# Engine reassignment and finer hand-offs in a two-block transformer kernel: keys and bonus on VectorE, expert flushes, split attention maxima, row products, final norm

**Profile.** One profiled execution on the slowest core, in us unless ns is written; L12 is line 12 of the kernel. 1 busy time (PEld: TensorE's weight loads), 2 busy tenths in 40 slices (PEclk: granted clock), 3 DMA queues, 4 the chain that ended last, 5 costly groups with the idle time before them and its releaser, 6 DMA issues.

```text
span 1546.6 us, 27104 instructions
## 1 busy us (share of the span) xinstructions
PE 1482.4 (96%) x9143; PEld 1309.8 (85%) x9143; DVE 1173.4 (76%) x1813; ACT 814.3 (53%) x1303; POOL 59.0 (4%) x65
## 2 busy tenths in 40 slices
PE   7999899999999999999998999999999999999997
PEld 6889688988898978888897988888888887888886
DVE  5956867988898977777668687777877765687775
ACT  6525656777777754344546643444434346554342
POOL 1320000000000000000002000000000000000000
PEclk9999999999999999999999999999999999999999
DMA  7312244999799966555432565564655642455651
GB/s 275 123 62 89 82 157 152 354 334 350 281 354 337 350 212 227 187 184 199 150 137 82 178 204 181 187 202 155 210 181 188 198 128 95 147 182 189 198 181 69
DMA packets 82150, 299.69 MB, mean 194 GB/s; under 512 B 9278, under 2 KB 9406, under 8 KB 81952
## 3 DMA queue, kind: packets, MB, share of 16 engines
q1 hardware_dynamic: 79632, 289.97, 55.1%
q0 software_dynamic: 2160, 8.66, 1.7%
q10 hardware_dynamic: 288, 0.12, 0.0%
HBM read 297.59 MB, written 1.11 MB: 193 GB/s over the span
## 4 chain that ended last, share of the span: by engine, by line
PE 86%; DVE 7%; ACT 4%; issue 1%; DMA 0%; POOL 0%; DVEq 0%; SPq 0%; POOLq 0%; ACTq 0%
PE ps L2172 19%; PE ps L1881 15%; PE ps L1882 15%; PE ps L1883 15%; PE ps L2170 11%; PE ps L2169 3%; DVE w_lo L1148 2%; PE ps L1887 2%; ACT w_hi L659 1%; PE ps L2090 1%; PE ps L2058 1%; PE ps L1894 1%; DVE xT L1208 1%; ACT xT L761 1%; PE ps L2395 1%
## 5 line engine op out<-in xcount | busy, mean ns | idle before, releaser
L1148 DVE TENSOR_TENSOR w_lo<-raw,w_hi 128x1024 fp32r<-128x1024 f32 x549 | 654.5, 1222 | 176.1 <-ACT w_hi L659 173.6
L659 ACT ACTIVATE w_hi<-raw 128x1024 fp32r<-128x1024 f32 x549 | 550.0, 1054 | 294.3 <-PE ps L1883 251.5
L2172 PE MATMUL ps<-xT,w_hi 128*128 128x512 f32 x1232 | 439.0, 396 | 0.0
L2170 PE MATMUL ps<-xT,w_lo 128*128 128x256 f32 x1408 | 364.7, 279 | 0.0
L2170 PEld LDWEIGHTS ps<-xT,w_lo 128*128 128x128 f32 x1408 | 265.3, 188 | 14.3
L2172 PEld LDWEIGHTS ps<-xT,w_hi 128*128 128x128 f32 x1232 | 231.2, 188 | 47.5
L1881 PE MATMUL ps<-w_hi,xT 128*128 128x256 f32 (+3 forms) x848 | 259.6, 306 | 8.9 <-DVE w_lo L1148 6.4
L1883 PE MATMUL ps<-w_hi,xT 128*128 128x256 f32 (+3 forms) x848 | 250.0, 295 | 0.0
L1882 PE MATMUL ps<-w_lo,xT 128*128 128x256 f32 (+3 forms) x848 | 249.9, 295 | 0.0
L1881 PE MATMUL ps<-w_hi,h_hi 128*128 128x512 f32 x480 | 188.2, 392 | 4.7 <-DVE h_lo L1402 4.7
L1882 PE MATMUL ps<-w_lo,h_hi 128*128 128x512 f32 x480 | 187.5, 391 | 0.0
(11 more groups left out here) (346 smaller groups left out, 1601.0 us busy)
## 6 DMA issues: line engine op xcount, KB each, us to landing
raw<-in_wstream SPq DMA_DIRECT2D x549, 512.0 KB, 4.6
arena<-bias_rows POOLq DMA_DIRECT2D x2, 2048.0 KB, 13.4
const<-in_const POOLq DMA_DIRECT2D x1, 1112.0 KB, 7.7
x_res<-in_x SPq DMA_DIRECT2D x2, 512.0 KB, 4.3
arena<-in_mem POOLq DMA_DIRECT2D x1, 1024.0 KB, 6.8
out<-arena SPq DMA_DIRECT2D x2, 512.0 KB, 2.6
smallw<-in_smallw POOLq DMA_DIRECT2D x1, 768.0 KB, 4.5
prow<-in_prow POOLq DMA_DIRECT2D x1, 512.0 KB, 5.2
```

The source lines that it names most:

```text
L659: nc.scalar.activation(w_hi[:, slot, lo:hi], raw[:, slot, lo:hi], ACT.Copy).then_inc(S_(f"hi_{part_}"), 1)
L1148: tt(w_lo[:, slot, lo:hi], raw[:, slot, lo:hi], w_hi[:, slot, lo:hi].bitcast(F32), ALU.subtract).then_inc(S_(f"lo_{part_}"), 1)
L2170: low = mm(bank[:, 0:S], w_lo[:, s, c:c + P], xT_hi[:, k, :], start=False, stop=False)
L2172: last = mm(bank, w_hi[:, s, c:c + P], both, start=False, stop=k == KD - 1)
```

**Timings so far.**

- median of 3 runs: 1552.57 us (1551.86 to 1556.23)
- profiled execution, own time: 1548.43 us
- profiled execution, span: 1546.6 us
- TensorE (PE) busy: 1482.4 us, 96%
- TensorE weight loads (PEld): 1309.8 us, 85%
- VectorE (DVE) busy: 1173.4 us, 76%
- ScalarE (ACT) busy: 814.3 us, 53%
- GpSimd (POOL) busy: 59.0 us, 4%
- chain of waits that ended last: PE 86%, DVE 7%, ACT 4%, issue 1%
- mean granted TensorE clock: 0.99

**Computes.**

```python
def second_block(x, norm_g, final_g, ...):
    h = x
    for layer in range(DEPTH_2):
        g = norm_g[layer]
        h = h + 0.5 * swiglu(rmsnorm(h, g[0]), ffn_w1[layer, 0], ffn_w3[layer, 0], ffn_w2[layer, 0])
        u = rmsnorm(h, g[1])
        i = layer // 2
        if layer % 2 == 0:
            mix = hybrid_ab_mixer(u, rel_bias_table, hyb_w_in[i], ...)
        else:
            mix = swa_sink_mixer(u, rel_bias_table, swa_w_in[i], ...)
        h = h + mix
        h = h + 0.5 * swiglu(rmsnorm(h, g[2]), ffn_w1[layer, 1], ffn_w3[layer, 1], ffn_w2[layer, 1])
    return rmsnorm(h, final_g)
...
def reference(...):
    x = first_block(x, mem, positions, attn_norm, w_in, ...)
    return second_block(x, norm_g_2, final_g_2, rel_bias_table_2, ...)
```

**Modification.** Five parts. (1) In the recurrent stage the keys `kp` and the bonus products `rw_rk` move from GpSimd to VectorE in fused instructions; the sums for the norm of the keys are taken at step 11 instead of 14, and the first side projection stands ahead of the products that use the inverse norm; ScalarE's evacuations of the turned tiles stand between split pieces. (2) In the experts, evacuation and low part of a group's result go by halves, three quarters of the second gather stand ahead of the flush's product, and the scatter of groups 0 to 2 for the first tokens stands ahead of the last one. (3) In both woven attentions of the second block maxima and evacuations stand between or ahead of split pieces. (4) The products that spread the inverse root over a row (`rstd_rows`) stand inside a projection slot. (5) The final norm works per half and per token tile, with a square root on ScalarE and a reciprocal on VectorE; one quarter of the output is made by GpSimd and ScalarE. The residual adds after a feed-forward wait per half.

```diff
@@ sync and gpsimd @@
-                sp.wait_ge(S_("final"), t + 1)
-                sp.dma_start(out[t * P:(t + 1) * P, :], scaled[:, t, :]).then_inc(S_("out_written"), 16)
-            sp.wait_ge(S_("out_written"), 16 * T)
+                for half in (1, 0)[:T - t]:
+                    c = slice(512 * half, 512 * half + 512)
+                    sp.wait_ge(S_("final"), 2 * t + 2 - half)
+                    sp.dma_start(out[t * P:(t + 1) * P, c], scaled[:, t, c]).then_inc(S_("out_written"), 16)
+            sp.wait_ge(S_("out_written"), 32 * T)
...
-            order = [c for c, n in enumerate(norms) if n["norm"]] + [len(norms)]
+            order = [c for c, n in enumerate(norms) if n["norm"]]
...
-            k_, kp, a_ = rw_x[:, 2:4, :], two["kp"], two["a"]
+            kp, a_ = two["kp"], two["a"]
             pool.wait_ge(S_("rw_sig"), 2)
             for j in range(2):
                 nc.gpsimd.tensor_scalar(kp[:, j, :], a_[:, j, :], 1.0, pc("k_a")[:, j:j + 1], ALU.subtract, ALU.mult
                                         ).then_inc(S_("rw_pool"), 1)
-            pool.wait_ge(S_("rw_parts"), 3)
+            pool.wait_ge(S_("rw_parts"), 2)
             nc.gpsimd.tensor_tensor(kk_inv.rearrange("p t h -> p (t h)"), kk_sum, minus_half, ALU.pow).then_inc(
                 S_("rw_pool"), 1)
-            pool.wait_ge(S_("rw_pool"), 2)
-            nc.gpsimd.tensor_tensor(kp, kp, k_, ALU.mult).then_inc(S_("rw_pool"), 1)
-            pool.wait_ge(S_("rw_pool"), 4)
-            nc.gpsimd.tensor_tensor(kp, kp, k_, ALU.add).then_inc(S_("rw_pool"), 1)
-            pool.wait_ge(S_("rw_pool"), 5)
-            nc.gpsimd.tensor_tensor(rw_rk, rw_rk, kp, ALU.mult).then_inc(S_("rw_pool"), 1)
...
-            for i in range(5, sum(n["norm"] for n in norms) + 1):
+            for i in range(5, sum(n["norm"] for n in norms)):
                 inverse_rms(i)
+            pool.wait_ge(S_("prow_loaded"), 32)
+            pool.wait_ge(S_("y_added"), 4 * len(ffs) - 1)
+            nc.gpsimd.tensor_tensor(scaled[:, 1, 0:512], x_res[:, 1, 0:512], pr("final_g")[:, 0:512], ALU.mult
+                                    ).then_inc(S_("final_gained"), 1)
...
@@ scalar: experts @@
                         act.wait_ge(S_("d_used"), plus(MOE0 + F - 1, i, per))
                     nc.scalar.activation(h_hi[:, b, 0:P], ps[:, 6 + b, 0:P], ACT.Copy).then_inc(S_("ht_hi"), 1)
 
-                def evac(g):
+                def evac(g, half):
                     act.wait_ge(S_("d_used"), MOE0 + GROUP_TILES * (g + 1))
-                    nc.scalar.activation(y_hi[:, g, :], ps[:, 2 * (g % 2):2 * (g % 2) + 2, :].rearrange(
-                        "p b s -> p (b s)"), ACT.Copy).then_inc(S_("y_hi_ready"), 1)
+                    nc.scalar.activation(y_hi[:, g, 512 * half:512 * half + 512], ps[:, 2 * (g % 2) + half, :],
+                                         ACT.Copy).then_inc(S_("y_hi_ready"), 1)
 
                 def tile(g, f, i, per):
                     F = GROUP_TILES * g + f
                     n, b = MOE0 + F, F % 2
                     if g % 2 or f:
                         h_hi_part(F - 1, i, per)
-                    if g % 2 and f == 1:
-                        evac(g - 1)
+                    if g % 2 and f in (1, GROUP_TILES - 2):
+                        evac(g - 1, int(f > 1))
                     split_hi(n + 1, "a", i, per)
                     act.wait_ge(S_("b_used"), plus(n + 1, i, per))
                     if F >= 2:
@@ -878,9 +880,12 @@
 
                 def flush(g):
                     h_hi_part(GROUP_TILES * (g + 1) - 1)
-                    evac(g)
                     if g == 1:
-                        gather(1)
+                        gather(1, range(3))
+                    for half in range(2):
+                        evac(g, half)
+                    if g == 1:
+                        gather(1, (3,))
 
                 group_tiles(act, tile, flush)
...
@@ scalar: first stage @@
                 ins.then_inc(S_("rw_exp"), 1)
             nc.scalar.activation(fac, fac, ACT.Exp, scale=-KAPPA).then_inc(S_("rw_exp"), 1)
             side_out(QKV0, 0)
-            split_all(QKV0 + 1)
+            split_hi(QKV0 + 1, "a")
             side_out(QKV0, 1)
             act.wait_ge(S_("rw_tok"), 1)
             nc.scalar.activation(v_tok.rearrange("p t s -> p (t s)"), ps[:, 4, :], ACT.Copy)
             nc.scalar.activation(b_tok, ps[:, 5, 0:S], ACT.Copy)
             nc.scalar.activation(k_tok, ps[:, 5, S:2 * S], ACT.Copy)
             nc.scalar.activation(rk_sum.rearrange("p t h -> p (t h)"), ps[:, 3, 0:8], ACT.Copy).then_inc(S_("tok_ready"), 1)
+            split_hi(QKV0 + 1, "b")
+            split_hi(QKV0 + 1, "d")
             for c in range(T):
                 act.wait_ge(S_("rw_gram"), c + 1)
                 for i in range(2):
...
@@ scalar: hybrid and sliding-window attention, final norm @@
                     act.wait_ge(S_("idx_sum"), t)
                 nc.scalar.activation(relu.rearrange("p i j s -> p (i j s)"), ps[:, 0:4, :].rearrange("p b s -> p (b s)"),
                                      ACT.Relu).then_inc(S_("relu_ready"), 1)
+                if t:
+                    nc.scalar.activation(fac, fac, ACT.Exp, scale=0.0)
                 evacuate_slot(HYB0 + 4 + t)
-            split_all(HYB0 + 7)
             u = HYB_ATT[0]
-            for i in range(3):
+            for i, part_ in enumerate(PIECES):
+                split_hi(HYB0 + 7, part_)
                 attention_step(*HYB_ATT, u + i)
             evacuate_slot(HYB0 + 6)
             for i, part_ in enumerate(PIECES):
@@ -1112,8 +1121,9 @@
             evacuate_slot(SWA0 + 2)
             for i, part_ in enumerate(PIECES):
                 attention_step(*ATT4, u + 6 + i)
+                if part_ == "d":
+                    evacuate_slot(SWA0 + 3)
                 split_hi(SOUT0, part_)
-            evacuate_slot(SWA0 + 3)
             attention(*ATT4, u + 9)
             norm(10)
             for n in range(SOUT0, FFD0):
@@ -1122,11 +1132,24 @@
             feed_forward(*ffs[4], 11, ("evacuated", evac_until(FFD0 - 1), FFD0))
 
             act.wait_ge(S_("rstd_ready"), sum(n["norm"] for n in norms))
+            nc.scalar.activation(final_std, rstd, ACT.Sqrt)
             for t in range(T):
-                act.wait_ge(S_("y_added"), 4 * len(ffs) - 2 + 2 * t)
-                ins = nc.scalar.activation(scaled[:, t, :], x_res[:, t, :], ACT.Square, scale=D ** -0.5,
-                                               accum_out=ssq[:, t:t + 1])
-            ins.then_inc(S_("ssq_ready"), 1)
+                for half in range(2):
+                    act.wait_ge(S_("y_added"), 4 * len(ffs) - 3 + 2 * t + half)
+                    nc.scalar.activation(at(16 + 4 * t + 2 * half, 512), x_res[:, t, 512 * half:512 * half + 512],
+                                         ACT.Square, scale=D ** -0.5, accum_out=half_ss[:, t, half:half + 1]
+                                         ).then_inc(S_("ssq_ready"), 1)
+                base = sum(n["norm"] for n in norms)
+                act.wait_ge(S_("ssq_ready"), base + 2 * t + 2)
+                act.wait_ge(S_("final_eps"), t + 1)
+                nc.scalar.activation(final_std[:, t:t + 1], half_ss[:, t, 1:2], ACT.Sqrt, bias=half_ss[:, t, 0:1]
+                                     ).then_inc(S_("head_std"), 1)
+            act.wait_ge(S_("final_rstd"), T)
+            act.wait_ge(S_("final_gained"), 1)
+            nc.scalar.activation(scaled[:, 1, 0:512], scaled[:, 1, 0:512], ACT.Copy, scale=rstd[:, 1:2]
+                                 ).then_inc(S_("final0"), 1)
+            act.wait_ge(S_("final0"), 1)
+            act.dma_start(out[P:2 * P, 0:512], scaled[:, 1, 0:512]).then_inc(S_("out_written"), 16)
 
 
         @block.vector
...
@@ vector: residual adds @@
                 if not gated:
                     dve.wait_ge(S_("part_ready"), lates[c] + 1)
                 for t in range(T):
-                    dve.wait_ge(*((S_("d_used"), n0 + tiles) if t else (S_("y_tile"), index + 1)))
                     for half in range(2):
+                        if t and half:
+                            dve.wait_ge(S_("d_used"), n0 + tiles)
+                        else:
+                            dve.wait_ge(S_("y_tile"), 3 * index + 2 * t + half + 1)
                         stt(x_res[:, t, 512 * half:512 * half + 512], ps[:, 2 * t + half, :],
                             1.0 if gated else rstd_part[:, t:t + 1], x_res[:, t, 512 * half:512 * half + 512], ALU.mult,
                             ALU.add).then_inc(S_("y_added"), 1)
 
-            def gather(pair):
...
@@ vector: experts @@
 
                 def flush(g):
                     h_lo_part(GROUP_TILES * (g + 1) - 1)
-                    low(g)
                     if g == 1:
-                        gather(1)
+                        gather(1, range(3))
+                    for half in range(2):
+                        low(g, half)
```

(121 more changed lines are left out.)

**Effect.** The edit saved 1.4% of the run time.

| | before | after |
|---|---|---|
| median of the timed runs | 1552.21 us | 1531.51 us (1529.48 to 1534.75, 4 runs) |
| ratio | 1 | 0.9861, 95% interval 0.9821 to 0.9900 |
| span of the profiled execution | 1546.6 us | 1528.7 us |
| TensorE busy | 1482.4 us | 1478.0 us |
| TensorE idle in the span (the difference) | 64.2 us | 50.7 us |

The change is 20.7 us faster; I had forecast 12.3 us. The traces are 17.9 us apart: TensorE is idle for 13.5 us less, and busy for 4.4 us less although its products are the same 9143.

What follows compares the result with a forecast made beforehand. TensorE was taken to bound the kernel, busy 1482.4 of 1546.6 us, so only its idle time could be gained. Terms summed to 14.3 us, less 2 us: 12.3 us, 1552.6 to about 1540 us, range 1534 to 1546.

Steps and rivals of the forecast that it cites:

- the 2 us taken back for waits that move: Whole kernel: 2 us off the summed gain, for waits that only move to the next split piece.
- My terms: Gains summed over experts 4.7, attention 4, row products 1.6, first stage 0.5 and the end 3.5: 14.3 us.
- First stage: Side projection covers TensorE's 2.1 us wait for GpSimd; with VectorE's longer chain, 0.5 us gain.
- VectorE's chain: First stage: products taken over by VectorE make its chain longer by about 1.2 us.
- Experts: Flushes after groups 1 and 3: gather or scatter products fill the waits for h, whole 4.7 us gained.
- Attention: Waits for maxima (5.4 us) and ScalarE's evacuations (1.8 us): of 7.2 us, 4 gained.
- my way to 1558 us: Busier VectorE delays split pieces by 1.2 us in each of a dozen slots, eating everything; slower given 0.02.
- Row products: Inside a slot: projection steps cover the 1.8 us wait for GpSimd's power, 1.6 us gained.
- The end: Final norm by halves and tokens leaves less work behind the last matrix product: 3.5 us less.

Runs made afterwards that it cites:

- second set: The kernel after, unchanged, run once more against the kernel before: 1529.09 us, ratio 0.9852.

**Why the prediction was wrong: the waits were in it, the clock and a shared port were not.**

The direction and the mechanism (TensorE's idle time is filled) held; the size did not. The change is worth 20.7 us and I had said 12.3, with a range that ended 2.5 us above the measured time. Two steps failed: the 2 us taken back for waits that move, and the granted clock, which I had at nothing without a reason.

**The main cause of the gain is idle time of TensorE that is now filled.** Its busy time covers 96% of the span, and it stood idle for 64.2 us before and 50.7 us after, 13.5 us less. Without what the granted clock costs, the traces differ by 14.5 us. My terms summed to 14.3 us, and from that sum I then took 2 us back for waits that would move to the next split piece. This step failed: the waits for split pieces are 7.0 us before and 6.8 us after. Waits did move, but to other producers: 1.1 us for the scaled `cq`, 0.8 us more for the residual adds behind the experts, 0.8 us for VectorE in the first stage. They are inside the terms below. That the sum of the terms still came out near 14.5 us is luck: three were too large, by 1.2, 1.2 and 1.0 us, two too small, by 1.4 and 1.3 us, and 1.1 us was not listed at all (0.7 us in the stretches of the feed-forwards, 0.4 us between the first stage and the routing).

**The step that was missing is the granted clock.** The trace before has seven drops to half speed (1.2 GHz in place of 2.4 GHz), 3.4 us each, ahead of its end; the trace after has the time of five. That is 3.4 us of the 17.9 us between the traces. In the timed runs it is more: the kernel before ran at a median mean clock of 0.988 (40 runs), the kernel after at 0.992 and, in a second set, at 0.996. Within one kernel the time grew by 1.2 to 1.4 us for each 0.001 of clock lost (0.9 in the first four runs of the kernel after), so I estimate 0.004 at about 5 us. 14.5 and 5 come near the 20.7 us. The estimate is rough: in the second set 0.008 would be 10 us, and 14.5 and 10 are more than the 21.8 us measured there.

Part of that clock belongs to the change. Right at the end of the 3.7 us wait for a maximum in the hybrid attention the clock fell in all three traced kernels that kept this wait idle, and in none of the five that had it filled or shortened. Filling it with products that nothing reads made the stretch about 1.5 us shorter though no work had moved. For the other two drops of the trace before that are missing after (behind the 1.8 us wait at the row products, and in the sliding-window layer) the runs show no such tie: two other kernels kept the first wait idle without a drop behind it, and in a second trace of the kernel after two drops stand in the sliding-window layer. Of 18 runs with the new order in both attentions one had a mean clock of 0.985 or less, of 76 with the old order in one or both 29 had. That comparison is loose: the runs come from more than one chip, and the kernel before itself had only 6 in 40. The rest has no cause that the runs show: the kernel of before with its 3.7 us wait and its 1.8 us wait filled was no faster as a whole (ratio 1.0031), because drops came elsewhere, in code that was the same. So how much of the 5 us belongs to the change stays open, and so does what decides whether a given short wait is followed by a drop. The Trainium skill, "TensorE: Matmul & The Clock Gate", section "What's actually happening", says that the gate goes by how busy TensorE has been and lists two states, half and full rate. The traces agree on the two states: every record of the clock stands at 0.5 or 1.0.

**First stage: 0.5 us forecast, 1.9 measured.** The wait of 2.1 us for GpSimd is gone. I had priced VectorE's chain as 1.2 us longer there, because it takes over products from GpSimd. It got shorter, and TensorE's new wait for VectorE in this stage is only 0.8 us. The timelines before (VectorE, then GpSimd):

```profile
45.80 3.44 DVE L1498 TENSOR_TENSOR_SCAN arena<-const,arena 128x128 f32<-128x128 f32 x4
49.27 1.60 DVE L1504 TENSOR_TENSOR arena<-arena 128x512 f32<-128x512 f32 x1
```

```profile
46.25 1.33 POOL L589 TENSOR_TENSOR arena<-arena 128x512 f32<-128x512 f32 x1
47.66 1.29 POOL L591 TENSOR_TENSOR arena<-arena 128x512 f32<-128x512 f32 x1
49.03 1.29 POOL L593 TENSOR_TENSOR arena<-arena 128x512 f32<-128x512 f32 x1
```

and VectorE after, with the products that it took over in L1541 and L1543:

```profile
46.02 1.36 DVE L1528 TENSOR_TENSOR_SCAN arena<-const,arena 128x128 f32<-128x128 f32 x4
47.42 0.69 DVE L1534 TENSOR_TENSOR arena<-arena 128x512 f32<-128x512 f32 x1
...
48.44 0.69 DVE L1541 SCALAR_TENSOR_TENSOR arena<-arena 128x512 f32<-128x512 f32 x1
49.16 0.88 DVE L1543 SCALAR_TENSOR_TENSOR arena<-arena,pcol 128x256 f32<-128x256 f32 x2
```

The four scans took 3.44 us beside GpSimd's products and 1.36 us without them, the sum of 512 elements 1.60 and 0.69 us: 3.0 us that VectorE had spent behind GpSimd. The new instructions cost 1.6 us and replace two cheap ones. The same scans took 3.4 us in each of the four traced kernels that kept GpSimd's products, and 1.4 us in each of the four that did not. The Trainium skill, "SBUF — State Buffer", section "Who interferes with whom", says that a VectorE instruction with two SBUF inputs contends with a GpSimd instruction that reads SBUF; the trace agrees, with two of the four scans before at 1.42 and 1.45 us and the others at about 0.40. The row of 1.60 us stood in the timeline beside the 0.69 us that I priced with, and would have told it.

**Experts: 4.7 us forecast, 3.5 measured, and between 3.5 and 5.4 us in the five traces that have the part.** Both waits for the low part of h at the flushes are filled (4.7 us; one of 0.7 us stands elsewhere). The missing 1.2 us did not go to split pieces, whose waits in this stage fell from 5.2 to 4.6 us. It went to that one wait of 0.7 us and to the wait for the residual adds behind the experts, which grew from 0.5 to 1.3 us. That second wait grew in all five traces, to 0.8 to 1.3 us.

**Attention: 4 us forecast, 5.3 measured at equal clock** (2.5 in the hybrid layer, 2.8 in the sliding-window layer with its row products), and 8.7 with the two drops. With the order of the sliding-window layer and its row products alone put back the kernel took 1532.3 against 1529.1 us, 3.2 us. The fear that VectorE's split pieces would come too late in a dozen slots, my way to 1558 us, did not come true: no wait for them of over 1.1 us is in the trace, and all of them together are 6.8 us, before 7.0.

**Row products (they spread the inverse root of a norm over a row): 1.6 us forecast, 0.4 measured at the hybrid layer.** The 1.8 us wait for GpSimd's power went, but TensorE then waits 1.1 us in the next step for VectorE's scaled `cq`. This new wait is not there in each trace: a second trace of the kernel after has it with 0.9 us and gains 0.6 us, and two other kernels with the same order of this layer (the attention part and the row products alone, and the sliding-window layer put back) don't have it and gain 1.5 and 1.3 us, near the forecast. The drop of clock behind the row products was 1.7 us more, and it was missing in the trace after, as it was in two kernels that kept the wait.

**The end: 3.5 us forecast, 2.5 measured.** I had only one add and a half square behind the last product, and so far it came true: one add stands there and not two, 0.7 us less. But the square of the last half starts 1.0 us after that add has ended (1523.6 against 1522.6 us). On ScalarE the first tile's root stands ahead of the second tile's two squares, it waits for VectorE's small addition behind the four adds, and so the squares start only at 1523.0 us. That is read from the trace and the program; no run moves the root behind the squares.

With the attention part and the row products alone the kernel took 1544.3 us against 1552.0, with all the others alone 1549.4 us. Together that is 10.3 us, half of what the whole change gives, though in the traces each part's stretches shrink about as they do in the whole. Much of the difference goes with the clock: 7 of 10 runs of the second kernel stood at 0.980 to 0.983, where the kernel before has a median of 0.988. By the 1.2 to 1.4 us for each 0.001 that is some 6 us.

**What to carry to other kernels.**

Where one engine is busy nearly all the time, the waits in front of it add up. A wait that is filled can leave another one a step later, so look for the next producer that TensorE needs there and take the remainder off that term, not as a lump off the sum. Keep in mind that a drop of TensorE's clock may follow a wait of a microsecond and more, and read the clock of every run before parts are compared: a few microseconds of real gain can hide behind it. When work goes from GpSimd to VectorE, look for VectorE instructions that overlap GpSimd's and are longer than their like, for they give time back.

**What the runs showed of the hardware.**

- The granted clock fell to half behind waits of 1.6 us (in one of four traces, there for 23.9 us), 1.8 us (in one of three) and 3.7 us (in three of three). Waits of 2.3 us for h had no drop behind them in two traces, and in a third one each. I had expected waits so short in a TensorE that is 96% busy to cost only themselves.
- Products of 256 columns issue 0.12 us apart at the full clock and 0.21 us apart at half.
- A scan of 128 elements on VectorE takes 0.40 us, and up to 1.45 us beside a GpSimd product of 1.3 us.
